# Samples' retention states and queries as three bf16 parts each, nine products, with the sum over the products on VectorE

**Trace summary.** How to read it: one execution, slowest core, us unless ns; L and a number is a source line. 1 busy time by engine, 2 the same in 40 slices (tenths; PEclk the granted TensorE clock), 3 DMA queues, 4 the chain that set the end, 5 groups by cost and what they waited for, 6 DMA issues and landing times.

```text
span 2163.9 us, 46376 instructions
## 1 busy us (share of the span) xinstructions
PE 2127.7 (98%) x18543; PEld 2106.4 (97%) x18543; DVE 1425.2 (66%) x2692; ACT 923.9 (43%) x1255; POOL 60.7 (3%) x78
## 2 busy tenths in 40 slices
PE   7999999998999999999999999999999999999997
PEld 7999999997999999999999999999999999999997
DVE  7677776557788867765656566665655556666666
ACT  5554433332444434444434343444434344444444
POOL 1000000000010000000000000000000000000000
PEclk9999999998999999999999999999999999999999
DMA  7565545653555556676566566656666566666653
GB/s 268 174 192 177 182 162 183 202 182 98 156 167 189 185 165 212 215 230 205 196 191 210 186 206 194 217 193 200 201 199 201 180 204 207 204 215 199 202 178 126
DMA packets 114055, 414.16 MB, mean 191 GB/s; under 512 B 13249, under 2 KB 13505, under 8 KB 113633
## 3 DMA queue, kind: packets, MB, share of 16 engines
q1 hardware_dynamic: 101088, 365.29, 52.4%
q0 software_dynamic: 8480, 30.24, 4.4%
q10 hardware_dynamic: 4320, 16.22, 1.9%
HBM read 387.36 MB, written 24.26 MB: 190 GB/s over the span
## 4 chain that ended last, share of the span: by engine, by line
PE 96%; DVE 3%; ACT 0%; issue 0%; DMA 0%; DVEq 0%; SPq 0%; ACTq 0%
PE bank L851 31%; PE bank L852 30%; PE bank L853 30%; PE bank L1017 2%; PE bank L925 1%; PE bank L980 1%; DVE wlo L1095 1%; DVE pair L1128 0%; DVE stats L1156 0%; DVE xlo L1135 0%; PE bank L914 0%; PE bank L935 0%; DVE xlo L1140 0%; DVE acc L1740 0%; DMA acc<-xT 0%
## 5 line engine op out<-in xcount | busy, mean ns | idle before, releaser
L851 PE MATMUL bank<-xhi,whi 128*128 128x264 f32 x4096 | 1176.6, 287 | 20.0 <-DVE wlo L1095 11.9
L1095 DVE TENSOR_TENSOR wlo<-raw,whi 128x1024 fp32r<-128x1024 f32 x688 | 829.9, 1223 | 537.8 <-ACT whi L602 535.5
L852 PE MATMUL bank<-xlo,whi 128*128 128x264 f32 x4096 | 1164.3, 284 | 0.0
L853 PE MATMUL bank<-xhi,wlo 128*128 128x264 f32 x4096 | 1163.7, 284 | 0.0
L602 ACT CAST whi<-raw 128x1024 fp32r<-128x1024 f32 x688 | 708.1, 1046 | 647.7 <-PE bank L853 637.9
L851 PEld LDWEIGHTS bank<-xhi,whi 128*128 128x128 f32 x4096 | 774.9, 189 | 29.8 <-issue 14.5
L852 PEld LDWEIGHTS bank<-xlo,whi 128*128 128x128 f32 x4096 | 775.7, 189 | 0.3
L853 PEld LDWEIGHTS bank<-xhi,wlo 128*128 128x128 f32 x4096 | 771.8, 188 | 0.0
L851 PE MATMUL bank<-wexp_hi,whi 128*128 128x264 f32 x1152 | 328.0, 285 | 0.0
L852 PE MATMUL bank<-wexp_lo,whi 128*128 128x264 f32 x1152 | 326.6, 284 | 0.0
L853 PE MATMUL bank<-wexp_hi,wlo 128*128 128x264 f32 x1152 | 326.2, 283 | 0.0
(11 more groups left out here) (207 smaller groups left out, 1071.0 us busy)
## 6 DMA issues: line engine op xcount, KB each, us to landing
raw<-halves SPq DMA_DIRECT2D x688, 512.0 KB, 3.7
hid<-gates ACTq DMA_DIRECT2D x30, 528.0 KB, 4.6
gates<-stage POOLq DMA_DIRECT2D x17, 768.0 KB, 7.2
s_old<-ret_state POOLq DMA_DIRECT2D x8, 512.0 KB, 6.2
ret_sample<-s_new POOLq DMA_DIRECT2D x8, 512.0 KB, 4.1
gates<-route_mem POOLq DMA_DIRECT2D x5, 768.0 KB, 7.3
acc<-xT SPq DMA_DIRECT2D x4, 528.0 KB, 6.3
yT<-acc SPq DMA_DIRECT2D x8, 264.0 KB, 2.4
```

The source lines that it names most:

```text
L851: nc.tensor.matmul(out, whi[:, s, c], mh[c], start=start and c == 0, stop=False)
L852: nc.tensor.matmul(out, whi[:, s, c], ml[c], start=False, stop=False)
L853: mm = nc.tensor.matmul(out, wlo[:, s, c], mh[c], start=False, stop=stop and c == HALF - 1)
L1095: v.tensor_tensor(wlo[:, s], raw[:, s], whi[:, s].bitcast(F32), ALU.subtract).then_inc(lo_done, 1)
```

**Timings so far.**

- time before, median of 3: 2165.69 us (2165.11 to 2166.04)
- profiled execution: 2165.47 us, span 2163.9 us
- TensorE busy (matmul): 2127.7 us, 98%
- VectorE busy: 1425.2 us, 66%
- ScalarE busy: 923.9 us, 43%
- chain that ended last: PE 96%, DVE 3%
- mean granted clock of TensorE: 0.993

**Reference program.**

```python
qh = rotary(q.reshape(b, t, RET_HEADS, RET_HEAD_DIM).astype(jnp.float32), pos)
...
def step(s, blk):
    qc, kc, vc = blk
    sc = jnp.einsum('bnhd,bmhd->bhnm', qc, kc) * decay[None]
    o_in = jnp.einsum('bhnm,bmhe->bnhe', sc, vc)
    o_cross = jnp.einsum('bnhd,bhde->bnhe', qc, s) * xi[None, :, :, None]
    s_new = g_c[None, :, None, None] * s + jnp.einsum('bmhd,bmhe->bhde', kc * zeta[None, :, :, None], vc)
    return s_new, o_in + o_cross
...
mu = jnp.mean(o, axis=-1, keepdims=True)
var = jnp.mean(jnp.square(o - mu), axis=-1, keepdims=True)
o = ((o - mu) * lax.rsqrt(var + GN_EPS)).reshape(b, t, RET_WIDTH)
```

**Patch.** The samples' new states are taken apart into three bf16 parts, in a chain that goes between the engines: ScalarE copies part 0, VectorE subtracts, ScalarE copies part 1, VectorE subtracts into part 2, all in two groups of four samples. The queries are taken apart on VectorE in four small instructions. TensorE makes, for each sample, three accumulating bf16 matmuls of three columns in place of one fp32 matmul of one column. VectorE (`sample_outputs`) adds the three columns of each sample into `oT`, and the `mean` step waits for that through `os_ready`; ScalarE copies the prompt's 256 columns alone. In VectorE's program `ahead(r, 2)` now stands before `normed(h - 2)` and `gates_out(h - 1)`, and `sample_outputs` stands after `ahead(r, 3)`.

```diff
--- before.py
+++ after.py
@@ -263,6 +263,11 @@
         state2 = sb("state2", [P, P], F32, mix)
         s_old = sb("s_old", [P, NSAMPLE, P], F32, mix)
         s_new = sb("s_new", [P, NSAMPLE, P], F32, mix)
+
+        s_parts = sb("s_parts", [P, PARTS, NSAMPLE, P], BF16, mix)
+        s_rest = sb("s_rest", [P, NSAMPLE, P], F32, mix)
+        q_parts = sb("q_parts", [P, NSAMPLE, PARTS], BF16, mix)
+        q_rest = sb("q_rest", [P, NSAMPLE], F32, mix)
         oT = sb("oT", [P, T], F32, mix)
         dev = sb("dev", [P, T], F32, mix)
         gnorm = sb("gnorm", [P, T], F32, mix)
@@ -401,6 +406,12 @@
         st_done = sem("st_done")
         s1_ready = sem("s1_ready")
         snew_ready = sem("snew_ready")
+        s_part1 = sem("s_part1")
+        s_rest1 = sem("s_rest1")
+        s_part2 = sem("s_part2")
+        s_parts_ready = sem("s_parts_ready")
+        q_parts_ready = sem("q_parts_ready")
+        os_ready = sem("os_ready")
         st_stored = sem("st_stored")
         s_in = sem("s_in")
         o_done = sem("o_done")
@@ -550,7 +561,7 @@
             pool.dma_start(s_old[:], sret[0]).then_inc(s_in, 16)
 
             def head(h, last):
-                pool.wait_ge(snew_ready, h + 1)
+                pool.wait_ge(snew_ready, 2 * h + 2)
                 pool.dma_start(out_pret[h], state2[:]).then_inc(st_stored, 16)
                 pool.dma_start(sret_out[h], s_new[:]).then_inc(st_stored, 16)
                 if not last:
@@ -624,6 +635,13 @@
             def load_root(n):
 
                 nc.scalar.activation(warm[:, n + 1:n + 2], warm[:, 0:1], ACT.Abs_reciprocal_sqrt)
+
+            def state_parts(p):
+                for sem_, of, need, done in ((snew_ready, s_new, 0, s_part1), (s_rest1, s_rest, 1, s_part2)):
+                    for t in range(2):
+                        act.wait_ge(sem_, 2 * p + t + 1)
+                        some = slice(4 * t, 4 * t + 4)
+                        nc.scalar.copy(s_parts[:, need, some], of[:, some]).then_inc(done, 1)
 
             def swap(k):
                 nc.scalar.copy(swapped[0:64], bank[k][64:128, 0:T])
@@ -679,6 +697,7 @@
                 if att:
                     act.wait_ge(st_done, h)
                     nc.scalar.copy(state1[:], bank[7][:, 0:P]).then_inc(s1_ready, 1)
+                    state_parts(h - 1)
                 if tiles:
                     tile_done(r, 1)
                     if not first:
@@ -688,7 +707,7 @@
                     ahead(r, 2)
                 if att:
                     act.wait_ge(o_done, h)
-                    nc.scalar.copy(oT[:], bank[6][:, 0:T]).then_inc(o_ready, 1)
+                    nc.scalar.copy(oT[:, 0:NPROMPT], bank[6][:, 0:NPROMPT]).then_inc(o_ready, 1)
                     act.wait_ge(bank_free[3], h)
                     nc.scalar.activation(silu[:], silu[:], ACT.Silu).then_inc(silu_done, 1)
                 if tiles:
@@ -920,14 +939,19 @@
                 nc.tensor.matmul(bank[6][:, 0:P], v_tok[:, 0], scored[:, 0], start=True, stop=True)
                 nc.tensor.matmul(bank[6][:, P:2 * P], v_tok[:, 1], scored[:, 1], start=True, stop=False)
                 nc.tensor.matmul(bank[6][:, P:2 * P], state1[:], qx[:], start=False, stop=True)
-                pe.wait_ge(snew_ready, p + 1)
+
+                pe.wait_ge(q_parts_ready, p + 1)
+                pe.wait_ge(s_parts_ready, 2 * p + 2)
                 for b in range(NSAMPLE):
-                    mm = nc.tensor.matmul(bank[6][:, NPROMPT + b:NPROMPT + b + 1], s_new[:, b],
-                                          qT[:, NPROMPT + b:NPROMPT + b + 1], start=True, stop=True)
+                    at = NPROMPT + PARTS * b
+                    for n in range(PARTS):
+                        mm = nc.tensor.matmul(bank[6][:, at:at + PARTS], s_parts[:, n, b], q_parts[:, b],
+                                              start=n == 0, stop=n == PARTS - 1)
                 mm.then_inc(o_done, 1)
 
             def mean(p):
                 pe.wait_ge(o_ready, p + 1)
+                pe.wait_ge(os_ready, p + 1)
                 nc.tensor.matmul(bank[7][:, 0:T], ones, oT[:], start=True, stop=True).then_inc(mean_done, 1)
 
             def variance(p):
@@ -1208,11 +1232,36 @@
                                        in1=bank[7][:, P:2 * P], op0=ALU.mult, op1=ALU.add)
                 dve.wait_ge(s_in, (p + 1) * 16)
                 for t in range(2):
-                    last = v.scalar_tensor_tensor(
+                    v.scalar_tensor_tensor(
                         out=s_new[:, 4 * t:4 * t + 4, :], in0=s_old[:, 4 * t:4 * t + 4, :],
                         scalar=of_head("gone", p), in1=bank[4 + t][:].rearrange("p (b e) -> p b e", b=4),
-                        op0=ALU.mult, op1=ALU.add)
-                last.then_inc(snew_ready, 1)
+                        op0=ALU.mult, op1=ALU.add).then_inc(snew_ready, 1)
+                for t in range(2):
+                    some = slice(4 * t, 4 * t + 4)
+                    dve.wait_ge(s_part1, 2 * p + t + 1)
+                    v.tensor_tensor(s_rest[:, some], s_new[:, some], s_parts[:, 0, some], ALU.subtract)\
+                        .then_inc(s_rest1, 1)
+                for t in range(2):
+                    some = slice(4 * t, 4 * t + 4)
+                    dve.wait_ge(s_part2, 2 * p + t + 1)
+                    v.tensor_tensor(s_parts[:, 2, some], s_rest[:, some], s_parts[:, 1, some], ALU.subtract)\
+                        .then_inc(s_parts_ready, 1)
+
+            def query_parts(p):
+
+                dve.wait_ge(rot_ready, p * 2 + 2)
+                ch.did(v.tensor_copy(q_parts[:, :, 0], qT[:, NPROMPT:T]))
+                ch.wait()
+                ch.did(v.tensor_tensor(q_rest[:], qT[:, NPROMPT:T], q_parts[:, :, 0], ALU.subtract))
+                ch.wait()
+                ch.did(v.tensor_copy(q_parts[:, :, 1], q_rest[:]))
+                ch.wait()
+                v.tensor_tensor(q_parts[:, :, 2], q_rest[:], q_parts[:, :, 1], ALU.subtract).then_inc(q_parts_ready, 1)
+
+            def sample_outputs(p):
+                dve.wait_ge(o_ready, p + 1)
+                v.tensor_reduce(oT[:, NPROMPT:T], bank[6][:, NPROMPT:NPROMPT + PARTS * NSAMPLE]
+                                .rearrange("p (s n) -> p s n", n=PARTS), AX.X, ALU.add).then_inc(os_ready, 1)
 
             def deviation(p):
                 dve.wait_ge(o_ready, p + 1)
@@ -1269,12 +1318,12 @@
                     ahead(r, 1)
                 if att:
                     new_states(h - 1)
+                if loads_tiles(h) and not first:
+                    ahead(r, 2)
                 if norm:
                     normed(h - 2)
                 if att:
                     gates_out(h - 1)
-                if loads_tiles(h) and not first:
-                    ahead(r, 2)
                 if tiles:
                     tile_done(r, 1)
                     rotate(kT, 1, "cosk", "sink", h * 2)
@@ -1284,9 +1333,11 @@
                     ahead(r, 3)
                 if att:
                     dve.wait_ge(o_done, h)
+                    sample_outputs(h - 1)
                 if tiles:
                     tile_done(r, 2)
                     rotate(qT, 2, "cosq", "sinq", h * 2 + 1)
+                    query_parts(h)
                     if first:
                         ahead(r, 3)
                         ch.did(v.tensor_tensor(rx2[:], rx[:], rx[:], ALU.mult))
@@ -1303,7 +1354,7 @@
 
             for h in range(2):
                 head(h)
-            with ch.fori(2, HEADS, 12) as h:
+            with ch.fori(2, HEADS, 15) as h:
                 head(h)
             def conv_ahead(k):
```

**Outcome.** Slower: a run takes 2.7% more time than it did.

The changed kernel takes 2223.64 us against 2165.60 us before: 58.0 us more, a ratio of 1.0269 (95% interval 1.0253 to 1.0285). The profiled execution took 2223.89 us, its span is 2222.3 us, and the mean granted clock fell from 0.993 to 0.982. Each ratio further down is taken against runs of the kernel before from the same series; their median was 2165.1 us for the first four experiments and 2165.6 us for the last.

The account below looks back on a forecast made before the run. TensorE, never idle in the head stage, was taken to set the end. 2165.7 us before, plus 45 net for the mean's wait less the matmuls' saving, plus 10 for the clock, gave 2221 us; 8 in 10 between 2205 and 2240.

Parts of the forecast that it names:

- The limit: Head stage: TensorE has no idle time and sets the end; VectorE and ScalarE work is hidden while it lands in time.
- The length of the wait: Mean, behind halves 8 and 9: 4.6 us late; with the reordering 6.4 us later than before, TensorE idle for 7.3 us.
- a loss of 4.6 us: Head 1, which has no norm: loses 4.6 us, where six heads of the loop lose 6.4 us each.
- The reordering: VectorE's program: norm and gates come behind ahead 2, so ScalarE's swap of the query and everything behind it move by 1.7 us.
- the rotation of the key move by 4.4 us: VectorE: the key's rotation ends near 179.9 instead of 175.5, and ScalarE's swap of the query waits for it.
- The samples' matmuls: TensorE, each head: 24 bf16 matmuls take about 0.84 us instead of 1.68 us; 7 us saved over eight heads.
- The clock: Tile 3 starts at the lower clock after the idle stretch: 1 to 2 us for each of seven heads, some 10 us.
- Wait and saving together: Head stage: six heads lose 6.4 us each, head 1 4.6, the last about 2; some 45 us net.
- Splitting the states: VectorE and ScalarE: the splitting of the states should just fit behind tile 1; no cost was given.

Follow-up runs that it names:

- the first four experiments: Changed kernel with: sum moved up, 2190.9 us; reordering undone, 2213.28 us; 40 filler matmuls, 2216.13 us; norm, gates, sum before ahead 2, 2173.1 us.
- the last: Kernel before with the new wait alone: VectorE copies the samples' 8 columns behind ahead 3 and the mean waits; 2213.11 us, ratio 1.0217.

**Why the prediction was right.**

**Main cause.** TensorE's mean waits for a 0.17 us sum that VectorE's program puts behind the `wlo` of halves 8 and 9, and half 9 can be made only when tile 2 has been multiplied. TensorE wants the mean at that very moment. With that wait alone added to the old kernel, and no splitting, the time rose from 2165.6 to 2213.1 us, 47.5 of the 58.0 us; with the sum alone moved up in the new one, in front of the norm, it fell from 2223.6 to 2190.9 us.

**The limit.** The prediction took TensorE as never idle in this stage, so that any new wait of it goes straight into the time. The old kernel's mean waited for nothing; the new one's waits 51.4 us in eight heads, and that, the clock's share and the matmuls' saving make up the loss.

**The length of the wait.** The prediction added up who releases whom: end of tile 2, swap, two `whi`, the last `wlo`, sum. It gave 4.6 us of lateness without the reordering and an idle stretch of 7.3 us with it. With the wait alone in the old kernel the mean waited 4.48 us in each of seven heads; in the changed kernel it waited 7.22 us in a turn of the loop, 4.50 us in the first head and 3.40 us in the last. For the first head the prediction had a loss of 4.6 us, net of the cheaper matmuls; it was 4.50 - 1.10 = 3.4 us, as tile 2 ends earlier there and the chain with it.

**The reordering.** It was said to add 1.7 us in each of six heads, since `ahead(r, 2)` is paced by ScalarE and ends no earlier in front of the norm, while norm and key rotation come later. With the norm put back in front the mean's wait fell by 10.3 us, 1.6 us in each of six heads, and the time by 10.4 us. It is the smaller part. That the size came out so well is partly luck: the prediction had the rotation of the key move by 4.4 us, from well ahead of the end of tile 2 to behind it, and put all of that down to the reordering. With the norm back in front, the rotation was still behind the end of tile 2, and the swap waited for it; the splitting had moved it there, and in part the earlier end of tile 2.

**The samples' matmuls.** The saving was undersized. From the row of 64-column bf16 matmuls (0.035 us each) 0.84 us was forecast for 24, a saving of 0.84 us a head; they took 0.58 us, 0.024 us each, a saving of 1.10 us a head and 8.8 us in all. The Trainium skill, page "TensorE: Matmul & The Clock Gate", section "Wait — 56ns, not 53.3ns?", states that starts of matmuls never come closer than about 25 ns however few columns they have. The trace agrees with it, 0.58 / 24 = 0.024 us.

**The clock.** The prediction put 1 to 2 us for each of seven heads on it, 10 us in all. A turn lost 2.11 us to it, about 15 us over seven heads, half as much again. Wait and saving together were put at 45 us and came to 51.4 - 8.8 = 42.6 us. The two errors, 5 us too little and 2.4 us too much, partly cancel, and that is luck too: so the sum, 2221 us, came within 3 us of the 2223.6 measured. With 40 filler matmuls in front of the wait, and 1.9 us more of filling and waiting in all, the kernel became 7.5 us faster: the clock is a cost of its own beside the wait.

The sum by the measured terms: 51.4 us of wait + 7 x 2.11 us of clock - 8 x 1.10 us saved = 57.4 us, against 58.0 us measured. The 2.11 us are what one turn left over, so the sum tests only that the other turns are like that one.

**Splitting the states.** It was said to fit just behind tile 1. TensorE never waited for the parts, so that holds for the products. But it was taken as free, and that step missed. With sum and norm both in better places the kernel took 2173.1 us, 8.0 us more than before, since the variance then waits 13.5 us in all for a VectorE that has more to do ahead of it. In the changed kernel it lengthens the wait of the mean: with the reordering undone and the splitting kept the mean waited 41.1 us, with the wait alone in the old kernel 34.0 us, and the times were the same, 2213.3 and 2213.1 us. So the splitting takes back what the cheaper matmuls give. The 51.4 us are 34.0 us from the place of the sum, 7.1 us from the splitting and the earlier end of tile 2, and 10.3 us from the reordering.

**What to carry to other kernels.**

When an engine in the critical place gets a new thing to wait for, look at where its producer stands in its own engine's program and what that place already waits for: the cost is that whole chain, not the 0.17 us of the instruction. If something ahead of it can only begin when the waiting engine has finished its last piece, the two take turns instead of overlapping. Moving a refill ahead of other work helps only when the refill is ready to run; where another engine paces it, everything behind it just comes later. Work added to an engine that has idle time is not free either, when something behind it in that engine's program is soon wanted by the critical engine: here the splitting on VectorE used up the 8.8 us that it was there to gain.

**What the runs showed of the hardware.**

The granted clock fell around idle stretches much shorter than the 7.2 us of the changed kernel, and not each time. With the sum alone moved up, it fell after 2.12 us of waiting, when TensorE had been busy again for over a microsecond (0.88 from 166 to 167 us, 0.50 behind that). With the filler matmuls in front of the wait, of two idle stretches of 2.39 and 2.37 us in successive turns only the second was followed by 0.50. In the last head of the changed kernel TensorE stood idle for 3.40 us, and the clock stayed at 1.00 from 318 to 328 us. The Trainium skill, page "TensorE: Matmul & The Clock Gate", section "Why this matters for your kernels", says that idle gaps between bursts of matmuls take the engine back to the lower clock. The traces agree with that: 0.50 stood behind the 7.22 us of waiting in the changed kernel. They show beside it that a wait of some 2 us can cost nearly as much again. With the filler matmuls, a turn with a wait of 2.39 us took 35.39 us while the clock held, and the next, with a wait of 2.37 us and the clock at 0.50 behind it, 36.98 us.
